# Two of the four modulation vectors made in the heads: block products and adds on VectorE, the sum over the partitions on TensorE

**Profile.** How to read it: one execution, slowest core, us unless ns; L and a number is a source line. 1 busy time by engine, 2 the same in 40 slices (tenths; PEclk the granted TensorE clock), 3 DMA queues, 4 the chain that set the end, 5 groups by cost and what they waited for, 6 DMA issues and landing times.

```text
span 2707.3 us, 39734 instructions; the slowest of 8 cores (2689.9 to 2707.3 us)
## 1 busy us (share of the span) xinstructions
PE 2566.0 (95%) x14601; PEld 1292.2 (48%) x14704; DVE 1316.8 (49%) x2152; ACT 779.7 (29%) x1502; POOL 362.7 (13%) x432
## 2 busy tenths in 40 slices
PE   1789999999999999999999999999999999999997
PEld 1435557575755444444444444444444444444443
DVE  0566544454545665744444444544545313362347
ACT  3324253443536433322222222222222211111112
POOL 1000000000000000122323222322321000000000
PEclk9989999999999999999999999999999999999999
DMA  9949486868456576464756556565563566797665
GB/s 215 224 81 175 99 157 137 157 138 156 103 126 169 188 239 173 123 149 104 173 127 147 147 125 152 132 140 148 125 152 90 190 236 212 259 344 256 230 232 208
DMA packets 147391, 456.02 MB, mean 168 GB/s; under 512 B 10880, under 2 KB 86784, under 8 KB 114304
## 3 DMA queue, kind: packets, MB, share of 16 engines
q0 software_dynamic: 36800, 230.18, 41.4%
q1 hardware_dynamic: 109824, 219.10, 23.9%
q10 hardware_dynamic: 576, 4.19, 0.5%
HBM read 488.56 MB, written 114.29 MB: 223 GB/s over the span
## 4 chain that ended last, share of the span: by engine, by line
PE 87%; DVE 5%; DMA 4%; issue 3%; ACT 1%; DVEq 0%; SPq 0%; POOL 0%; ACTq 0%; POOLq 0%
PE ps L1166 39%; PE ps L1182 19%; PE ps L952 13%; PE ps L1129 7%; PE ps L1043 3%; DMA arena<-w_ada 2%; DMA arena<-x 1%; PE ps L971 1%; PE ps L1096 1%; PE ps L1066 1%; DMA arena<-w_in 1%; PE ps L1019 1%; PE ps L1006 0%; DMA x1d<-arena 0%; DVE arena L1626 0%
## 5 line engine op out<-in xcount | busy, mean ns | idle before, releaser
L1166 PE MATMUL ps<-arena 128*128 128x512 f16 x4928 | 1064.4, 379 | 3.2 <-DVE arena L1679 2.1
L1166 PEld LDWEIGHTS ps<-arena 128*128 128x128 f16 x4928 | 482.0, 98 | 584.4 <-issue 4.1
L1182 PE MATMUL ps<-arena 128*128 128x512 f16 x2376 | 513.0, 379 | 1.0 <-DVE arena L1786 1.0
L952 PE MATMUL ps<-arena 128*128 128x512 bf16 x1913 | 443.1, 384 | 13.2 <-DVE arena L1511 6.7
L1767 DVE TENSOR_TENSOR arena<-ps,arena 128x512 f32<-128x512 f32 x264 | 181.9, 691 | 482.2 <-PE ps L1166 478.3
L1182 PEld LDWEIGHTS ps<-arena 128*128 128x128 f16 x2376 | 232.4, 98 | 281.6 <-issue 1.5
L952 PEld LDWEIGHTS ps<-arena 128*128 128x128 bf16 x1984 | 191.8, 99 | 227.4 <-issue 20.7
L1399 ACT ACTIVATE arena<-ps 128x512 f32<-128x512 f32 x264 | 157.4, 597 | 394.3 <-PE ps L1166 394.2
L1129 PE MATMUL ps<-arena 128*128 128x512 bf16 x996 | 224.4, 379 | 1.5
L1403 ACT ACTIVATE arena<-arena 128x512 f32<-128x512 f32 x132 | 83.1, 629 | 313.5 <-DVE arena L1767 313.4
L1129 PEld LDWEIGHTS ps<-arena 128*128 128x128 bf16 x1024 | 98.3, 98 | 110.7
(11 more groups left out here) (142 smaller groups left out, 1990.9 us busy)
## 6 DMA issues: line engine op xcount, KB each, us to landing
arena<-wsc POOLq DMA_DIRECT2D x56, 1024.0 KB, 7.1
arena<-w_ada POOLq DMA_DIRECT2D x48, 1024.0 KB, 13.2
arena<-x SPq DMA_DIRECT2D x28, 1024.0 KB, 11.2
actd<-arena SPq DMA_DIRECT2D x44, 640.0 KB, 6.4
arena<-w_gate POOLq DMA_DIRECT2D x22, 1024.0 KB, 9.2
arena<-w_up POOLq DMA_DIRECT2D x22, 1024.0 KB, 13.4
arena<-w_down POOLq DMA_DIRECT2D x44, 512.0 KB, 6.6
wsc<-arena SPq DMA_DIRECT2D x44, 512.0 KB, 4.9
```

What stands on the lines that cost most here:

```text
L952: ins = e.matmul(PS[b][:, :], lhsT=sl[:, kc, fc * 128:(fc + 1) * 128], rhs=hT[tt][:, kc, :], start=(kc == 0), stop=(kc == KC - 1))
L1166: ins = e.matmul(PS[b + which][:, :].rearrange("p (a b) -> p a b", b=128), lhsT=weight_form(jp, which, i, kc), rhs=token_form(p, i, kc), s ...
L1182: ins = e.matmul(PS[4 * s_ + m][:, :], lhsT=ch[:, j, m * 128:(m + 1) * 128], rhs=sl[:, j, :], start=(k0 + j == 0), stop=(k0 + j == NJP - 1))
```

**Timings so far.**

- median of 3 runs: 2711.31 us
- the three runs: 2710.7, 2711.31, 2920.57 us
- the profiled execution: 2708.87 us, span of the slowest core 2707.3 us
- spans of the 8 cores: 2689.9 to 2707.3 us
- PE busy (TensorE, matmuls): 2566.0 us, 95%
- PEld busy (weight loads): 1292.2 us, 48%
- DVE busy (VectorE): 1316.8 us, 49%
- ACT busy (ScalarE): 779.7 us, 29%
- POOL busy (GpSimd): 362.7 us, 13%
- DMA: 456.02 MB, mean 168 GB/s

**Reference program.**

```python
c_act = silu(c)                                   # (B, 2048)
mod = (c_act @ w_ada + b_ada)[:, None, :]         # (B, 1, 6 * 2048)
sh1, sc1, g1, sh2, sc2, g2 = split(mod, 6)        # in the kernel v = 0 .. 5
h = rmsnorm(x, norm1_g) * (1 + sc1) + sh1
proj = h @ w_in                                   # pool | q | k | v | g
...                                               # pooling; retention with rotary q, k
x = x + g1 * (mixed_heads @ w_out)
h2 = rmsnorm(x, norm2_g) * (1 + sc2) + sh2        # v = 3 (sh2) and v = 4 (sc2)
x = x + g2 * ((silu(h2 @ w_gate) * (h2 @ w_up)) @ w_down)
return rmsnorm(x, final_g)
```

**Change tried.** For the vectors 3 and 4 (16 of the 32 slabs of the heads) VectorE multiplies each row block of the slab, 128 x 256, by its column of c (now float32, from `cT_sb`) and adds it to one of two float32 accumulators, even and odd blocks apart. It does so in two steps of the plan, eight blocks in the round of the slab and eight in the next; in the round after that TensorE sums the accumulators over the partitions, with four float32 matmuls against a column of ones (`msum`). The slab's buffer is now freed by VectorE's last operation on it. The vectors 2 and 5, and 0 and 1, are made as before.

```diff
--- before.py
+++ after.py
@@ -129,6 +129,7 @@
 X_SLOT = [0, 1, 2, 3, 4, 5, 6, 7, 0, 1, 2, 3, 8, 9, 10, 2]
 MODS = [(v, cb) for v in (3, 4, 2, 5) for cb in range(8)]
 MOD_SLOT = ["W2", "A1"]
+BY_VECTOR = (3, 4)
 GU_SEQ = [(0, 0), (1, 0), (0, 1), (1, 1)] + [(jp, p) for jp in range(2, 20) for p in range(2)] + [(20, 0), (21, 0), (20, 1), (21, 1)]
 NQ = len(GU_SEQ)
 GU_AT = {key: q_ for q_, key in enumerate(GU_SEQ)}
@@ -171,6 +172,7 @@
         self.nstg = 0
         self.stat_used = {}
         self.nstat = 0
+        self.sums_due = []
         self.opening()
         self.pools()
         self.heads()
@@ -203,11 +205,25 @@
 
 
     def mod_slab(self, v, cb, bank):
+        if v in BY_VECTOR:
+            self.add("macc", v, cb, 0)
+            self.sums_due += [("macc", v, cb, 1), ("msum", v, cb, bank)]
+            return
         self.add("mod", v, cb, bank, self.freed[bank])
         if v == 1 and cb >= 3:
             self.freed[bank] = ("modT", 1, cb)
         elif cb == 7:
             self.freed[bank] = ("modT", v)
+
+    def due(self):
+        if self.sums_due:
+            kind, v, cb, x_ = self.sums_due.pop(0)
+            if kind == "macc":
+                self.add("macc", v, cb, x_)
+            else:
+                self.add("msum", v, cb, x_, self.freed[x_])
+                if cb == 7:
+                    self.freed[x_] = ("modT", v)
 
     def ada_load(self):
         if self.nada < 8:
@@ -498,6 +514,7 @@
             except StopIteration:
                 return
             self.rounds += 1
+            self.due()
             if (self.nmod - 8) * 88 < (self.rounds - 17) * 32:
                 self.mod_step()
             acc += rate
@@ -538,6 +555,8 @@
             pos += 4
         while self.nmod < 8 + len(MODS):
             self.mod_step()
+        while self.sums_due:
+            self.due()
         self.add("a2")
 
 
@@ -770,7 +789,8 @@
     ident = ar.alloc((128,), BF16)
     identh = ar.alloc((128,), F16)
     tmpf = ar.alloc((128,), F32)
-    epsb = ar.alloc((1,), F32)
+    consts = ar.alloc((2,), F32)
+    epsb, onesf = consts[:, 0:1], consts[:, 1:2]
     a1 = ar.alloc((KC,), F32)
     a2 = ar.alloc((KC,), F32)
     g1n_sb = ar.alloc((KC,), F32)
@@ -848,6 +868,7 @@
     rstg = [ar.at(o_MISC + 11776 + i * 1024, (2, 256), BF16) for i in range(3)]
     assert o_MISC + 11776 + 3072 <= o_KV1
     b1 = modT[:, 0, :]
+    macc = [ar.at(o_EX + i * 1024, (256,), F32) for i in range(2)]
 
 
     wo = [ar.at(o_, (4096,), BF16) for o_ in (o_KV0 + 8192, o_W[0], o_W[2], o_W[1], o_CS, o_hT, o_hT + 8192, o_hT + 16384)]
@@ -970,6 +991,18 @@
                     for kc in range(KC):
                         ins = e.matmul(PS[b][:, col:col + 1], lhsT=sl[:, kc, i * 128:(i + 1) * 128], rhs=cact[:, kc:kc + 1],
                                        start=(kc == 0), stop=(kc == KC - 1))
+                ins.then_inc(*done("pe", "modmm", v, cb))
+
+            elif kind == "msum":
+                v, cb, b, fr = a
+                w.wait_ge(*at("ones"))
+                w.wait_ge(*at("macc", v, cb, KC - 1))
+                if fr:
+                    w.wait_ge(*at(*fr))
+                for i in range(2):
+                    col = 256 + 16 * v + 2 * cb + i
+                    for s_ in range(2):
+                        ins = e.matmul(PS[b][:, col:col + 1], lhsT=macc[s_][:, i * 128:(i + 1) * 128], rhs=onesf, start=(s_ == 0), stop=(s_ == 1))
                 ins.then_inc(*done("pe", "modmm", v, cb))
 
             elif kind == "xtr":
@@ -1477,11 +1510,31 @@
         for kind, *a in plan.steps:
             if kind == "init":
                 e.memset(epsb, EPS).then_inc(*done("dve", "eps"))
+                e.memset(onesf, 1.0).then_inc(*done("dve", "ones"))
                 w.wait_ge(*at("identf"))
                 e.tensor_copy(out=ident, in_=tmpf).then_inc(*done("dve", "ident"))
                 e.tensor_copy(out=identh, in_=tmpf).then_inc(*done("dve", "identh"))
 
-            elif kind == "mod":
+            elif kind == "macc":
+                v, cb, part = a
+                if part == 0:
+                    w.wait_ge(*at("cact1"))
+                    if (v, cb) == (3, 0):
+                        e.tensor_copy(out=cT_sb, in_=cact).then_inc(*done("dve", "cactf"))
+                        w.wait_ge(*at("cactf"))
+                    elif cb > 0 or v == 4:
+                        w.wait_ge(*at("modmm", *MODS[MODS.index((v, cb)) - 1]))
+                    w.wait_ge(*at("ada", v, cb))
+                sl = v256(slab[MOD_SLOT[cb % 2]])
+                for kc in range(8 * part, 8 * part + 8):
+                    if kc < 2:
+                        ins = e.tensor_scalar(out=macc[kc % 2], in0=sl[:, kc, :], scalar1=cT_sb[:, kc:kc + 1], scalar2=None, op0=ALU.mult)
+                    else:
+                        w.wait_ge(*at("macc", v, cb, kc - 2))
+                        ins = e.scalar_tensor_tensor(out=macc[kc % 2], in0=sl[:, kc, :], scalar=cT_sb[:, kc:kc + 1], in1=macc[kc % 2], op0=ALU.mult, op1=ALU.add)
+                    ins.then_inc(*done("dve", "macc", v, cb, kc))
+
+            elif kind in ("mod", "msum"):
                 v, cb, b, _ = a
                 if cb == 7 and v != 1:
                     w.wait_ge(*at("modmm", v, 7))
@@ -1928,7 +1981,9 @@
             elif kind == "modload":
                 i, = a
                 v, cb = MODS[i]
-                if i >= 2:
+                if i >= 2 and MODS[i - 2][0] in BY_VECTOR:
+                    w.wait_ge(*at("macc", *MODS[i - 2], KC - 1))
+                elif i >= 2:
                     w.wait_ge(*at("modmm", *MODS[i - 2]))
                 else:
                     w.wait_ge(*at("modmm", 0, 7))
```

**Estimate beforehand.** VectorE was to become the bound, just, at 198 of 196 us where the sixteen slabs lie. The sum was 2711 - 1 + 30 = 2740 us, with 2712 to 2772 us eight times in ten.

**After the run.** Run time went up by 2.2%.

The change makes the kernel slower: 2769.71 us (median of 7 runs) against 2712.14 us, ratio 1.0215, 95% interval 1.0201 to 1.0229, so 58 us more.

What follows compares the result with a forecast made beforehand.

Steps and rivals of the forecast that it cites:

- The stall: In the heads, VectorE's blocks of eight overrun the round and hold up TensorE: 0.6 us a round over 44 rounds, 26 us.
- the score mask: VectorE work behind each block of eight in program order, wanted by TensorE one round later; no separate size given.
- VectorE becomes the bound, just: In the stretch of the sixteen slabs, 324 to 520 us, VectorE's 96 plus 102 us make 198 of 196 us.
- Late slab loads: VectorE waits for slabs, whose buffers come free some 7 us later: 4 us more.
- TensorE gains nothing: Four float32 matmuls a slab, 0.75 us, replace 32 one-column matmuls, 0.81 us: TensorE wins about 1 us.
- The price of VectorE's work: Sixteen operations of 128x256 a slab on VectorE at 0.40 us each: 6.4 us a slab, 102 us in all.

**Why the direction was right and the size half of what came.**

The main cause: VectorE walks its instructions in order, and each block of eight multiply-adds (3.2 us) delays what TensorE needs soon after it, the state update, the gating product and the sums themselves. TensorE therefore stands still: its idle time in the heads (from the first state-update matmul to the output projection) goes from 12.5 to 52.8 us, and after many of such stops it is granted 1.2 GHz in place of 2.4 for some us, which costs about 20 us more. With two of a slab's sixteen operations left in, and all else as in the change, the heads took 509.9 us against 560.2 with the change and 498.3 before.

- **No term for the clock: this is the larger failure.** The sum had the price of the work, a stall and late loads, and nothing for TensorE's clock, which was granted in full before (1.00 in the heads). It fell to 0.96 over the heads (0.92 from 324 to 574 us), and (1 - 0.96) x 560 = 22 us, of which 19 us fall on time in which TensorE was busy. It went with the idle time, if not in strict proportion: with one operation in a block 20 us of idle time and 8 us of clock, with four 31 and 13, with eight 53 and 22.
- **The stall: right in kind, too small, and in part in the wrong place.** 0.6 us a round over 44 rounds, 26 us, was forecast, with 4 us for late slabs. The idle time rose by 40 us, 0.9 us a round. The 0.6 us was not worked out from the forecast's own figures: rotary work of 1.2 to 3 us, a block of 3.2 us and 2 us of retention work overrun a round of 4.5 us by 1.9 to 3.7 us, in 32 rounds. Nor did it name where most of the waiting was to be: that TensorE's new sum would itself wait for VectorE. In the trace of the change VectorE ends 20 us of waits ahead of the sum and 12 us ahead of the state-update matmul (2 to 5 us before), and none is put down to the score mask, which the forecast had named. The two trade places. With TensorE's old matmuls kept and VectorE's blocks done beside them, the sum's wait was gone, the state-update matmul waited 21 to 24 us and the heads took 550.9 us, 9 us less. With the same operations placed ahead of the projection group the sum waited 4 us, the state-update matmul still 12, and the heads took 537.0 us, 23 us less: that much is due to place alone.
- **"VectorE becomes the bound, just": wrong.** It was busy 193 of the 250 us in which the sixteen slabs now lie, so a quarter of them idle. With the slabs of VectorE spread over twice as many rounds the heads took 560.1 us, as with the change; a lack of throughput would have eased. Volume over a long stretch was the wrong measure.
- **Late slab loads: the wrong engine.** 4 us were set for VectorE's waits for slabs. In the change it had none; TensorE's waits for loads rose from 2.8 to 9.3 us. The longest was for a load of w_in, which GpSimd issues right behind the load into a buffer that is now given back later. That does not hang on VectorE's time: with one operation in a block these waits were 8.7 us.
- **TensorE gains nothing: right.** The forecast set 0.75 us for the four float32 matmuls against 0.81 us for the 32 that they replace; measured 0.88 us from start to start.
- **The price of VectorE's work: right.** 0.40 us an operation and 102 us in all were forecast; eight take 3.25 us, and VectorE's busy time in the heads rose by 96 us, from 246 to 342.

So 2740 us was forecast, 28 us more, where 58 us came: the time was in the range of 2712 to 2772 us, but "slower by over 2%" had been given 0.13 only. By the medians of the heads the parts are 40 us of idle time, where 30 had been set, and 19 to 22 us of clock, where nothing had been; they make about the 62 us by which the heads grew (55.6 us on core 4), and the kernel ended 58 us later.

Not settled is how much of the blocks' price is their length: waits that VectorE ends were 6.2, 14.6 and 36.9 us with one, four and eight operations in a block, which speaks for length but changes the amount of work too, and two trials of four blocks of four in place of two of eight brought new waits for loads (564.5 and 554.9 us) and decide nothing. Nor is it settled which stop brings a fall of the clock: one of 2.78 us did on one core and did not on the next.

**What to carry to other kernels.**

An engine at half load is not half free. Where the leading engine runs only a round ahead, ask for each inserted block what stands behind it in the same in-order queue and who wants that how soon; put the block behind what is wanted, and count its overrun for each round, not the average. Ask the same of what the block itself makes: who reads it, and what else that reader waits for. And do not put the clock at nothing where TensorE is made to wait: in the eight changed kernels here each added microsecond of idle time came with 0.3 to 0.7 us of it (busy time at the lower clock alone; 40 us with 18 us in the change itself).

**What the runs showed of the hardware that was not expected.**

The fall of TensorE's clock comes after short stops: in the trace of the change the slice from 412 to 416 us has 1.68 us of matmuls and the next a granted clock of 0.57; a slice later it is 1.00 again. The shortest stop with a fall behind it was 1.32 us long, while one of 2.78 us brought a fall on core 4 (0.66 from 549 to 554 us) and none on core 5 (1.00). The pace shows the fall too: five matmuls of the retention output take 0.71 us at the high level (at 409.36 us) and 1.23 us just after a stop (at 418.00 us). And a chip may hold the clock lower in the dense stages alone: from 880 us one chip granted 0.92 to 0.95, and the kernel before took 2871.6 us on it, 2730 us on another, while in the heads of the kernels traced there it granted 0.95 to 0.99.
